# First LayerNorm of a decoder step: half of the sums moved from TensorE to GpSimd, and a fourth slab on unnormalised blocks

## The chip, the cores and the metric

The kernel runs on one core of a Trainium2 chip. The metric is the device time of one execution in microseconds, the median of several runs. The engines named below are TensorE (PE in the profile; PEld is its weight load), VectorE (DVE), ScalarE (ACT), GpSimd (POOL) and the queue that issues transfers, SyncE (SP).

## The reference, cut to what matters

One layer of a decoder is computed for 272 prompt tokens (16 learned ones in front) and 32 sample tokens. After the two token mixers and the output projection comes the part of this case:

```python
x = layer_norm(DEEPNORM_ALPHA * x + mix, ln1_g, ln1_b)      # over the 2048 channels
u = einsum('btd,de->bte', x, w_up)                          # 2048 -> 2 * 5632
c = conv_b + sum_j conv_w[j] * u_ext[:, j:j + Q]            # causal, 3 taps
gate, val = split(c, 2);  h = silu(gate) * val
x = layer_norm(DEEPNORM_ALPHA * x + h @ w_down, ln2_g, ln2_b)
```

`layer_norm` takes mean and variance of each token over its channels, so both are sums over all partitions and all sixteen channel blocks.

## The kernel before, in words

Channels lie on the 128 partitions, tokens along the free dimension; `z1` holds sixteen blocks of 128 channels. `z1q` is its part with the 290 tokens that are still needed (`NQ`). Each weight matrix is read once, in chunks of 128 x 1024 numbers (512 KB). A chunk goes through a ring of three: SP loads it into `raw`, ScalarE rounds it to `w_hi` (`hi(n)`), VectorE takes the rest `raw - w_hi` into `w_lo` (`lo(n)`, L1579), and TensorE multiplies: for each of four output tiles and each of two channel blocks the three products hi x hi, hi x lo, lo x hi (L504 to L506), 24 matmuls a chunk, into the four banks of G. `hi(n)` waits until the matmuls of chunk n - 3 are over, `lo(n)` for `hi(n)`, TensorE for `lo(n)`, and the load of chunk n for `lo(n - 3)`.

The up projection begins at chunk UP0 = 90 and has 22 slabs of eight chunks. The norm's mean and deviation are not known when it begins. So the first `YS` slabs multiply `y = ln1_g * z1`, unnormalised, split into `y_hi` (ScalarE, `scaled_high`) and `y_lo` (VectorE, `scaled_low`, L1989). Two more columns (292, `NW`) carry the products with ln1_g and ln1_b. At the end of such a slab ScalarE copies these two out (`keep_gb`), and VectorE puts the norm in: `put_norm_in` (L2115, mean times the g column minus G, which frees G; then L2119, times the reciprocal deviation in a bank of A). The later slabs multiply the normalised blocks `x_hi`, `x_lo`; each is made by `x1_scale` and `x1_rest` on VectorE (L1996, L2001) and `x1_high` on ScalarE (L1407), at the chunks that `X1_AT` lists, and in these slabs ScalarE alone frees G (`keep_up`).

The sums. `sq` holds the sixteen squares. `first_sums`, behind chunk 0 of slab 0, adds up blocks and squares with matmuls by ones, 16 and 16, four column groups in turn (L949, L955; two passes each in the profile). ScalarE copies the one partial sum out (`part_a`), VectorE the other (`part_b`). Behind chunk 1 `first_spread` (L963) adds the four groups and spreads the totals to all partitions. Then ScalarE keeps the mean (`mean_kept`), VectorE computes the variance (L2071, L2073), ScalarE the root, VectorE the reciprocal (L2077). GpSimd subtracts the mean from fifteen blocks (`centre`, L1079); after that its queue has the small copies of the convolution's context and tail (L1102, L1125). In the second norm, much later, GpSimd already adds up eleven blocks and squares (`gather`, L1090, L1094), which raises `z_gathered` and `sq_gathered`.

All order comes from the programs of the engines, each in its own queue, with semaphores between them: what stands behind a waiting instruction on the same engine waits too.

Of the kernel before, what the change touches and what calls it, by code (L numbers as in the profile page):

```python
# [10 lines left out]
T = TP + TS  # L11
# [18 lines left out]
KB = D // 128  # L30
# [10 lines left out]
UP0, NUP = 90, DFF // 256  # L41
# [6 lines left out]
M0 = META - 2  # L48
# [22 lines left out]
GATHERED = 11  # L71


YS = 3
X1_AT = {5: (0,), 6: (1,), 7: (2, 3), 8: (4,), 9: (5,), 14: (6,), 15: (7,), 16: (8, 9), 17: (10,),
         22: (11,), 23: (12,), 24: (13, 14), 25: (15,)}
HFIRST = 34


# [30 lines left out]
def layer(nc, xT, w_iq, w_ik, w_in, w_out, w_up, w_down, kT_cache, v_cache, ik_cache, pages,  # L110
# [129 lines left out]
    with ExitStack() as ctx:  # L240
# [260 lines left out]
        def _(pe):  # L501
# [442 lines left out]
            def first_sums():  # L944

                pe.wait_ge(g_free, 4 * SL_UP)
                for g in range(4):
                    for q in range(4):
                        mm = pe.matmul(A[32 * q:32 * q + 32, 1, 0:NQ], ones[:, 0:32], z1q[:, 4 * g + q, :],  # L949
                                       start=g == 0, stop=g == 3)  # L950
                mm.then_inc(part_mm, 1)
                pe.wait_ge(squared, KB)
                for g in range(4):
                    for q in range(4):
                        mm = pe.matmul(A[32 * q:32 * q + 32, 2, 0:NQ], ones[:, 0:32], sq[:, 4 * g + q, :],  # L955
                                       start=g == 0, stop=g == 3)
                mm.then_inc(part_mm, 1)

            def first_spread():
# [5 lines left out]
            def sums(z, tmp, slab, round_):  # L965

                n = z.shape[2]
                pe.wait_ge(z_gathered, GATHERED)
                pe.wait_ge(sq_gathered, GATHERED)
                pe.matmul(A[0:32, 1, 0:n], ones[:, 0:32], tmp[:, 1, :], start=True, stop=False)  # L970
                pe.matmul(A[32:64, 2, 0:n], ones[:, 0:32], tmp[:, 2, :], start=True, stop=False)
                for q in range(4):
                    pe.wait_ge(g_free, 4 * (slab + 3) + q + 1)
                    mm = pe.matmul(A[32 * q:32 * q + 32, 1, 0:n], ones[:, 0:32], z[:, 12 + q, :], start=q != 0, stop=True)
                mm.then_inc(part_mm, 1)
                for q in range(4):
                    pe.wait_ge(squared, KB * round_ + 12 + q + 1)
                    mm = pe.matmul(A[32 * q:32 * q + 32, 2, 0:n], ones[:, 0:32], tmp[:, 5 + q, :], start=q != 1, stop=True)
                mm.then_inc(part_mm, 1)
# [31 lines left out]

            for i in range(YS):
                for c in range(8):
                    if i == 0:
                        pe.wait_ge(y_low, CK * c + CK + 1)
                    chunk(UP0 + 8 * i + c, SL_UP + i, CK * c, 0, KB - 1, y_parts, NW)
                    if i == 0 and c == 0:
                        first_sums()
                    if i == 0 and c == 1:
                        first_spread()  # L1020
            for i in range(YS, NUP):
                for c in range(8):
# [19 lines left out]
        def _(pool):  # L1042
# [38 lines left out]
            def gather(z, tmp):  # L1081

                for k in range(1, 12):
                    if k < 4:
                        pool.wait_ge(shifted, 4 + k + 1)
                    else:
                        pool.wait_ge(g_free, 4 * SL_DN + k + 1)
                    if k > 1:
                        pool.wait_ge(z_gathered, k - 1)
                    pool.tensor_tensor(tmp[:, 1], z[:, 0] if k == 1 else tmp[:, 1], z[:, k], ALU.add).then_inc(z_gathered, 1)  # L1090
                    pool.wait_ge(squared, KB + k + 1)
                    if k > 1:
                        pool.wait_ge(sq_gathered, k - 1)
                    pool.tensor_tensor(tmp[:, 2], tmp[:, 5] if k == 1 else tmp[:, 2], tmp[:, 5 + k % 4],  # L1094
                                       ALU.add).then_inc(sq_gathered, 1)

            def conv_context(i):

                for a in range(2):
                    src = c_state[:, 2 * i + FB * a:2 * i + FB * a + 2, 0:16].rearrange("p j (b w) -> p j b w", w=2)  # L1100
                    dst = u_ext[:, 2 * a:2 * a + 2, PT:PT + 6 * DB].rearrange("p j (b w) -> p j b w", w=6)
                    pool.tensor_copy(dst[:, :, :, 0:2], src).then_inc(ctx_put, 1)  # L1102
# [3 lines left out]
            pool.wait_ge(v_out, 16)  # L1106
            pool.wait_ge(late_in, 96)
            conv_context(0)
            pool.wait_ge(y_low, KB + 1)
            centre(z1[:, :, M0:T], ln_a, CENTRE[0], 0)  # L1110
            for i in range(NUP):
# [25 lines left out]
        def _(act):  # L1137
# [5 lines left out]
            def hi(n):  # L1143
                m = n + RING - 1
                if RING <= m < MO:
                    act.wait_ge(lo_done, m - RING + 1)
                    act.dma_start(raw[:, slot_of(m), 0:8 * IKW if IK0 <= m < Q0 else CK * CW],
                                  weight_chunk(m)).then_inc(raw_in[slot_of(m)], 16)
                c = slot_of(n)
                width = 8 * IKW if IK0 <= n < Q0 else CK * CW  # L1150
                act.wait_ge(raw_in[c], 16 * loads(n))
                if n >= RING:
                    act.wait_ge(chunk_used, n - RING + 1)
                act.activation(w_hi[:, c, 0:width], raw[:, c, 0:width], ACT.Copy).then_inc(hi_done, 1)  # L1154
# [253 lines left out]

            def squares(g):
                if g:  # L1410
                    act.wait_ge(sq_gathered, 4 * g - 1)
                for q in range(4):
                    if g == 0:
                        act.wait_ge(shifted, 4 + q + 1)
                    else:
                        act.wait_ge(g_free, 4 * (SL_DN + g) + q + 1)
                    act.activation(ln_b[:, 5 + q], z2[:, 4 * g + q], ACT.Square).then_inc(squared, 1)
# [26 lines left out]
                    act.activation(tiny[:, 14:15], tiny[:, 15:16], ACT.Sqrt)  # L1444
            first_squares(3)
            scaled_high(3)
            hi(UP0 + 2)
            hi(UP0 + 3)
            act.wait_ge(part_mm, 1)
            act.activation(ln_a[:, 3], A[:, 1, 0:NQ], ACT.Copy).then_inc(part_a, 1)  # L1450
            hi(UP0 + 4)
            act.wait_ge(total_mm, 1)
            act.activation(ln_a[:, 0], A[:, 3, 0:NQ], ACT.Copy, scale=1.0 / (32 * D)).then_inc(mean_kept, 1)
            act.wait_ge(var_done, 1)
            act.activation(ln_a[:, 2], ln_a[:, 1], ACT.Sqrt, bias=tiny[:, 15:16]).then_inc(sd_done, 1)
            for c in range(5, 10):
                for k in X1_AT[c]:
                    x1_high(k)
                hi(UP0 + c)

            def keep_gb(i):

# [96 lines left out]
        def _(dve):  # L1559
# [503 lines left out]
            lo(UP0 + 2)  # L2063
            for k in range(12, 16):
                scaled_low(k)
            lo(UP0 + 3)
            dve.wait_ge(part_mm, 2)
            dve.tensor_copy(ln_a[:, 4], A[:, 2, 0:NQ]).then_inc(part_b, 1)
            lo(UP0 + 4)
            dve.wait_ge(mean_kept, 1)  # L2070
            then(dve.tensor_tensor(ln_a[:, 1], ln_a[:, 0], ln_a[:, 0], ALU.mult))  # L2071
            dve.wait_ge(total_mm, 2)
# [13 lines left out]
                for k in X1_AT.get(c + 1, ()):  # L2086
                    x1_scale(k)

            x1_next(4)
            for c in range(5, 10):  # L2090
                x1_next(c)
                x1_blocks(c)
                lo(UP0 + c)

            def tap(i, j, w):

# [197 lines left out]
```

## Time and profile before

| what | value |
|---|---|
| median of 3 runs | 1319.18 us (1318.65 to 1321.47) |
| profiled execution, its time | 1318.55 us |
| its span, first to last instruction | 1316.9 us |
| TensorE busy | 1292.8 us, 98% |
| VectorE / ScalarE / GpSimd busy | 60% / 46% / 14% |
| mean granted TensorE clock | 0.996 |

Busy time says which engine is the candidate; the chain of waits says whether it sets the end. Lists in order of time show a start, a duration, the engine, the line, the tiles as out<-in and the shape; in brackets stands the idle time before it and what ended it. Durations of matmuls overlap, since they are pipelined; their starts are what counts. Neighbouring instructions of one line may be merged into one row, with a count.

### The profile page before, as it was taken

How to read it: one execution, taken by the hardware profiler on the slowest of the kernel's cores; microseconds unless marked ns; L12 is line 12 of the kernel's file. 1: busy time of each engine (PE TensorE's matmuls, PEld its weight loads, DVE VectorE, ACT ScalarE, POOL GpSimd, SP SyncE). 2: the span in 40 equal slices, each digit the busy share in tenths (PEclk: the TensorE clock that was granted, in tenths of full speed). 3: DMA queues.
4: the chain of work that ended last, by engine and by line, in shares of the span. 5: the costliest groups of instructions: out<-in, count | busy, mean ns of one | idle time of the engine just before them, and what ended most of it. 6: DMA issues, size and time to landing. Idle time of an engine off the chain costs nothing.

```text
span 1316.9 us, 25359 instructions
## 1 busy us (share of the span) xinstructions
PE 1292.8 (98%) x9672; PEld 1206.5 (92%) x9672; DVE 789.4 (60%) x1303; ACT 600.3 (46%) x979; POOL 189.4 (14%) x303
## 2 busy tenths in 40 slices
PE   9999999999999999999999999999999999999995
PEld 9988777776669999999999999999999999999995
DVE  5658877774437798765565566556556545443434
ACT  4443322343334566654554564455456333333434
POOL 4510000013210030110010001001000500120202
PEclk9999999999999999999999999999999999999998
DMA  9878899989977455555555555555555655555552
GB/s 283 236 212 298 306 379 363 275 288 354 363 279 257 140 156 164 157 172 167 166 154 175 164 157 172 167 167 153 175 164 156 201 163 161 171 162 163 164 171 72
DMA packets 98988, 271.50 MB, mean 206 GB/s; under 512 B 13129, under 2 KB 21394, under 8 KB 98738
## 3 DMA queue, kind: packets, MB, share of 16 engines
q1 hardware_dynamic: 82978, 221.86, 54.7%
q10 hardware_dynamic: 8464, 28.88, 6.6%
q0 software_dynamic: 7424, 19.15, 4.2%
q8 instruction: 76, 1.25, 0.4%
q14 instruction: 46, 0.38, 0.1%
HBM read 264.66 MB, written 5.18 MB: 205 GB/s over the span
## 4 chain that ended last, share of the span: by engine, by line
PE 93%; DVE 3%; DMA 2%; issue 1%; ACT 1%; SPq 0%; ACTq 0%; DVEq 0%
PE G L504 28%; PE G L505 28%; PE G L506 27%; PE A L857 2%; PE A L672 2%; DMA k_ring<-in_kT_cache 1%; DMA raw<-in_w_iq 1%; PE A L772 1%; DVE w_lo L1579 1%; PE A L688 0%; DVE z L1985 0%; PE A L785 0%; ACT w_hi L1154 0%; PE A L599 0%; PE A L829 0%
## 5 line engine op out<-in xcount | busy, mean ns | idle before, releaser
L1579 DVE TENSOR_TENSOR w_lo<-raw,w_hi 128x1024 fp32r<-128x1024 f32 x353 | 436.0, 1235 | 384.4 <-ACT w_hi L1154 383.4
L1154 ACT ACTIVATE w_hi<-raw 128x1024 fp32r<-128x1024 f32 x353 | 372.7, 1056 | 487.9 <-PE G L506 439.9
L504 PE MATMUL G<-x_hi,w_hi 128*128 128x290 f32 (+1 forms) x1664 | 499.6, 300 | 2.6 <-DVE w_lo L1579 1.5
L505 PE MATMUL G<-x_lo,w_hi 128*128 128x290 f32 (+1 forms) x1664 | 494.4, 297 | 0.0
L506 PE MATMUL G<-x_hi,w_lo 128*128 128x290 f32 (+1 forms) x1664 | 491.3, 295 | 0.0
L504 PEld LDWEIGHTS G<-x_hi,w_hi 128*128 128x128 f32 x1664 | 312.3, 188 | 10.7 <-issue 9.5
L505 PEld LDWEIGHTS G<-x_lo,w_hi 128*128 128x128 f32 x1664 | 313.8, 189 | 0.2
L506 PEld LDWEIGHTS G<-x_hi,w_lo 128*128 128x128 f32 x1664 | 312.0, 188 | 0.0
L504 PE MATMUL G<-h_hi,w_hi 128*128 128x288 f32 x704 | 208.6, 296 | 0.0
L505 PE MATMUL G<-h_lo,w_hi 128*128 128x288 f32 x704 | 207.7, 295 | 0.0
L506 PE MATMUL G<-h_hi,w_lo 128*128 128x288 f32 x704 | 207.0, 294 | 0.0
L506 PEld LDWEIGHTS G<-h_hi,w_lo 128*128 128x128 f32 x704 | 132.6, 188 | 0.0
L505 PEld LDWEIGHTS G<-h_lo,w_hi 128*128 128x128 f32 x704 | 132.2, 188 | 0.1
L504 PEld LDWEIGHTS G<-h_hi,w_hi 128*128 128x128 f32 x704 | 131.9, 187 | 0.1
L2098 DVE SCALAR_TENSOR_TENSOR conv<-u_ext,cp_sb,conv 128x304 f32<-128x304 f32 x176 | 90.2, 533 | 38.5 <-ACT conv L1499 35.3
L1125 POOL COPY c_state<-u_ext 128x36 f32<-128x36 f32 x44 | 13.2, 300 | 371.6 <-ACT u_ext L1485 329.0
L1102 POOL COPY u_ext<-c_state 128x32 f32<-128x32 f32 x44 | 36.4, 857 | 168.5 <-DVE conv L2098 123.2
L504 PE MATMUL G<-y_hi,w_hi 128*128 128x292 f32 x192 | 57.5, 299 | 0.5 <-DVE conv L2115 0.5
L505 PE MATMUL G<-y_lo,w_hi 128*128 128x292 f32 x192 | 56.9, 296 | 0.0
L506 PE MATMUL G<-y_hi,w_lo 128*128 128x292 f32 x192 | 56.8, 296 | 0.0
L1499 ACT ACTIVATE conv<-u_ext,cp_sb 128x304 f32<-128x304 f32 x88 | 51.4, 635 | 0.0
L504 PE MATMUL G<-m_hi,w_hi 128*128 128x290 f32 x128 | 40.3, 315 | 0.0
(339 smaller groups left out, 1359.9 us busy)
## 6 DMA issues: line engine op xcount, KB each, us to landing
raw<-in_w_up SPq DMA_DIRECT2D x176, 512.0 KB, 3.6
raw<-in_w_down SPq DMA_DIRECT2D x88, 512.0 KB, 3.6
k_ring<-in_kT_cache SPq DMA_DIRECT2D x128, 256.0 KB, 4.8
raw<-in_w_in ACTq DMA_DIRECT2D x48, 512.0 KB, 5.0
raw<-in_w_out SPq DMA_DIRECT2D x32, 512.0 KB, 6.3
v_ring_x<-in_v_cache SPq DMA_DIRECT2D x32, 256.0 KB, 5.3
v_ring_x<-in_v_cache POOLq DMA_DIRECT2D x28, 256.0 KB, 6.2
v_ring_p<-in_v_cache SPq DMA_DIRECT2D x20, 256.0 KB, 5.3
```

Source lines behind the costliest of these rows:

```text
L504: pe.matmul(out, hi, xh, start=start, stop=False)
L505: pe.matmul(out, hi, xl, start=False, stop=False)
L506: return pe.matmul(out, lo, xh, start=False, stop=stop)
L672: mm = pe.matmul(A[32 * h:32 * h + 32, bank, :], q_pad[:, b, 2 * h:2 * h + 2, :], k_ring[:, slot:slot + UNIT, 128 * h:128 * h + 128], star ...
L772: mm = pe.matmul(A[0:rows, 0, col:col + keys], q_t[:, n, t0:t0 + rows], k_t[:, n // 2, 0:keys], start=True, stop=True)
L857: mm = pe.matmul(A[32 * i:32 * i + 32, 2, :], p_tok[:, b // 4, b % 4, UNIT * u + i, :], value_slot(w, i), start=u == 0, stop=u == 3)
L1102: pool.tensor_copy(dst[:, :, :, 0:2], src).then_inc(ctx_put, 1)
L1125: pool.tensor_copy(dst, src[:, :, :, 0:2]).then_inc(tail_put, 1)
L1154: act.activation(w_hi[:, c, 0:width], raw[:, c, 0:width], ACT.Copy).then_inc(hi_done, 1)
L1499: act.activation(conv[:, j, 0:UO], u_ext[:, j, 0:UO], ACT.Identity, scale=cp_sb[:, t, 0:1], bias=cp_sb[:, t, 3:4]).then_inc(conv_a, 1)
L1579: dve.tensor_tensor(w_lo[:, c, 0:width], raw[:, c, 0:width], w_hi[:, c, 0:width].bitcast(f32), ALU.subtract).then_inc(lo_done, 1)
L2098: return dve.scalar_tensor_tensor(out=conv[:, j, 0:UO], in0=u_ext[:, j, w:w + UO], scalar=cp_sb[:, t, w:w + 1], in1=conv[:, j, 0:UO], op0= ...
```

## The change

- `first_sums` moves from behind chunk 0 to behind chunk 4 of slab 0, `first_spread` from behind chunk 1 to behind chunk 5.
- Before it, GpSimd adds up blocks 0 to 8 into `ln_a[:, 1]` and squares 0 to 8 into `ln_a[:, 2]`: eight additions each, one after the other, each waiting for the one before. They start when G's last eviction of the output projection is done and stand in GpSimd's queue between the first context copies and `centre`.
- TensorE then sums the collected block and blocks 9 to 15: 8 matmuls instead of 16, and the same for the squares, each set behind a wait for GpSimd's eighth addition.
- `YS` is 4: four slabs work on unnormalised blocks. The x1 blocks are made later, beside slabs 0, 1 and 2, at the chunks of the new `X1_AT`.
- ScalarE's and VectorE's queues follow: `hi` and `lo` of chunks 2 to 7 stand before the waits for the partial sums, those of chunk 8 between partial sums and mean, those of chunk 9 behind root and reciprocal.
- The later waits on `z_gathered` and `sq_gathered` count eight more.

```diff
-YS = 3
-X1_AT = {5: (0,), 6: (1,), 7: (2, 3), 8: (4,), 9: (5,), 14: (6,), 15: (7,), 16: (8, 9), 17: (10,),
-         22: (11,), 23: (12,), 24: (13, 14), 25: (15,)}
+YS = 4
+X1_AT = {14: (0,), 15: (1,), 16: (2, 3), 17: (4,), 22: (5,), 23: (6,), 24: (7, 8), 25: (9,),
+         30: (10,), 31: (11,), 32: (12, 13), 33: (14, 15)}
+FIRST_GATHERED = 8
...
             def first_sums():
 
                 pe.wait_ge(g_free, 4 * SL_UP)
-                for g in range(4):
-                    for q in range(4):
-                        mm = pe.matmul(A[32 * q:32 * q + 32, 1, 0:NQ], ones[:, 0:32], z1q[:, 4 * g + q, :],
-                                       start=g == 0, stop=g == 3)
+                pe.wait_ge(z_gathered, FIRST_GATHERED)
+                for k in range(8, 16):
+                    q = 32 * (k % 4)
+                    mm = pe.matmul(A[q:q + 32, 1, 0:NQ], ones[:, 0:32], ln_a[:, 1] if k == 8 else z1q[:, k, :],
+                                   start=k < 12, stop=k >= 12)
                 mm.then_inc(part_mm, 1)
...
-                    if i == 0 and c == 0:
+                    if i == 0 and c == 4:
                         first_sums()
-                    if i == 0 and c == 1:
+                    if i == 0 and c == 5:
                         first_spread()
...
             conv_context(0)
+            pool.wait_ge(g_free, 4 * SL_UP)
+            z1q = z1[:, :, M0:T]
+            for src, acc, done in ((z1q, 1, z_gathered), (sq, 2, sq_gathered)):
+                pool.wait_ge(squared, FIRST_GATHERED + 1)
+                for k in range(1, FIRST_GATHERED + 1):
+                    if k > 1:
+                        pool.wait_ge(done, k - 1)
+                    pool.tensor_tensor(ln_a[:, acc], src[:, 0] if k == 1 else ln_a[:, acc], src[:, k], ALU.add).then_inc(done, 1)
             pool.wait_ge(y_low, KB + 1)
             centre(z1[:, :, M0:T], ln_a, CENTRE[0], 0)
...
-            hi(UP0 + 2)
-            hi(UP0 + 3)
+            for c in range(2, 8):
+                hi(UP0 + c)
             act.wait_ge(part_mm, 1)
             act.activation(ln_a[:, 3], A[:, 1, 0:NQ], ACT.Copy).then_inc(part_a, 1)
-            hi(UP0 + 4)
+            hi(UP0 + 8)
...
-            for c in range(5, 10):
-                for k in X1_AT[c]:
-                    x1_high(k)
-                hi(UP0 + c)
+            hi(UP0 + 9)
...
-            lo(UP0 + 3)
+            for c in range(3, 8):
+                lo(UP0 + c)
             dve.wait_ge(part_mm, 2)
             dve.tensor_copy(ln_a[:, 4], A[:, 2, 0:NQ]).then_inc(part_b, 1)
-            lo(UP0 + 4)
+            lo(UP0 + 8)
...
-            x1_next(4)
-            for c in range(5, 10):
-                x1_next(c)
-                x1_blocks(c)
-                lo(UP0 + c)
+            lo(UP0 + 9)
```

## Rows read from the trace of the kernel before

**Rows 1.** The page's part 4: share of the chain that ended last, by engine
```profile
PE 93%; DVE 3%; DMA 2%; issue 1%; ACT 1%; SPq 0%; ACTq 0%; DVEq 0%
```

**Rows 2.** Matmuls in order of time: start us, duration us, engine, line, op, tiles
```profile
449.07 2.16 PE L949 MATMUL A<-z,ones 128*32 128x290 f32 x32
451.05 2.14 PE L955 MATMUL A<-sq,ones 128*32 128x290 f32 x32
453.12 0.40 PE L504 MATMUL G<-y_hi,w_hi 128*128 128x292 f32 x1
...
456.46 1.14 PE L963 MATMUL A<-ln_a,ones 128*128 128x290 f32 x4
457.22 0.51 PE L504 MATMUL G<-y_hi,w_hi 128*128 128x292 f32 x1
```

**Rows 3.** Stretches: us; busy us of PE, PEld, DVE, ACT, POOL; clock, DMA, GB/s
```profile
449.00:453.10 4.10, 4.10 (x66) 1.98 (x64) 3.30 (x6) 2.13 (x3) 0.00 (x0) 1.00 0.26 49
502.90:528.60 25.70, 25.70 (x194) 25.70 (x193) 22.17 (x38) 17.05 (x32) 1.45 (x4) 1.00 0.57 164
```

**Rows 4.** Weight loads in order of time, the first of slabs 1 to 4
```profile
477.27 0.19 PEld L504 LDWEIGHTS G<-y_hi,w_hi 128*128 128x128 f32 x1 [0.67 <-DVE w_lo L1579]
502.99 0.19 PEld L504 LDWEIGHTS G<-y_hi,w_hi 128*128 128x128 f32 x1
528.70 0.19 PEld L504 LDWEIGHTS G<-x_hi,w_hi 128*128 128x128 f32 x1
554.28 0.19 PEld L504 LDWEIGHTS G<-x_hi,w_hi 128*128 128x128 f32 x1
```

**Rows 5.** VectorE in order of time
```profile
445.08 1.55 DVE L2059 TENSOR_TENSOR z<-G,z 128x290 f32<-128x290 f32 x4
446.66 1.81 DVE L1989 SCALAR_TENSOR_TENSOR y_lo<-z,ln_sb,y_hi 128x290 fp32r<-128x290 f32 x4
449.80 1.22 DVE L1579 TENSOR_TENSOR w_lo<-raw,w_hi 128x1024 fp32r<-128x1024 f32 x1 [1.32 <-ACT w_hi L1154]
461.08 1.97 DVE L2077 RECIPROCAL A<-ln_a 128x290 f32<-128x290 f32 x1 [0.29 <-ACT ln_a L1455]
476.65 1.78 DVE L2115 SCALAR_TENSOR_TENSOR conv<-ln_a,w_gb,G 128x290 f32<-128x290 f32 x4
```

**Rows 6.** GpSimd: `centre` in order of time; additions by line, ns least/median/most
```profile
458.23 13.86 POOL L1079 TENSOR_TENSOR z<-z,ln_a 128x290 f32<-128x290 f32 x15 [36.93 <-ACT ln_a L1453]
...
L1079 POOL TENSOR_TENSOR z<-z,ln_a x15: 692/914/1680, 458.2 to 471.2; 128x290 f32<-128x290 f32 x15
...
L1090 POOL TENSOR_TENSOR ln_b<-ln_b,z x10: 801/806/1782, 1127.7 to 1246.9; 128x288 f32<-128x288 f32 x10
```

**Rows 7.** VectorE and GpSimd beside each other, single instructions in order of time
```profile
464.21 0.75 DVE L2001 SCALAR_TENSOR_TENSOR x_lo<-z,ln_sb,x_hi 128x290 fp32r<-128x290 f32 x1 [0.18 <-ACT x_hi L1407]
470.12 0.53 DVE L2001 SCALAR_TENSOR_TENSOR x_lo<-z,ln_sb,x_hi 128x290 fp32r<-128x290 f32 x1
470.29 0.92 POOL L1079 TENSOR_TENSOR z<-z,ln_a 128x290 f32<-128x290 f32 x1
470.57 0.96 DVE L2001 SCALAR_TENSOR_TENSOR x_lo<-z,ln_sb,x_hi 128x290 fp32r<-128x290 f32 x1
471.17 0.91 POOL L1079 TENSOR_TENSOR z<-z,ln_a 128x290 f32<-128x290 f32 x1
471.45 1.72 DVE L1579 TENSOR_TENSOR w_lo<-raw,w_hi 128x1024 fp32r<-128x1024 f32 x1
```

**Rows 8.** The same two engines in the second norm
```profile
1177.04 1.40 DVE L1579 TENSOR_TENSOR w_lo<-raw,w_hi 128x1024 fp32r<-128x1024 f32 x1 [1.89 <-ACT w_hi L1154]
1177.32 1.78 POOL L1094 TENSOR_TENSOR ln_b<-ln_b 128x288 f32<-128x288 f32 x1
```

**Rows 9.** ScalarE: `hi` of chunk 4, behind chunk 1
```profile
456.72 1.06 ACT L1154 ACTIVATE w_hi<-raw 128x1024 fp32r<-128x1024 f32 x1 [5.00 <-PE G L506]
```

**Rows 10.** The page's part 6: issues, KB each, median us to landing
```profile
raw<-in_w_up SPq DMA_DIRECT2D x176, 512.0 KB, 3.6
```

More of the change, by code:

```diff
@@ L946, in first_sums @@
                 pe.wait_ge(g_free, 4 * SL_UP)
-                for g in range(4):
-                    for q in range(4):
-                        mm = pe.matmul(A[32 * q:32 * q + 32, 1, 0:NQ], ones[:, 0:32], z1q[:, 4 * g + q, :],
-                                       start=g == 0, stop=g == 3)
-                mm.then_inc(part_mm, 1)
[L952 to L956, printed above, removed]
+                pe.wait_ge(z_gathered, FIRST_GATHERED)
[3 more added lines that the diff above has]
+                                   start=k < 12, stop=k >= 12)
+                mm.then_inc(part_mm, 1)
+                pe.wait_ge(sq_gathered, FIRST_GATHERED)
+                for k in range(8, 16):
+                    q = 32 * (k % 4)
+                    mm = pe.matmul(A[q:q + 32, 2, 0:NQ], ones[:, 0:32], ln_a[:, 2] if k == 8 else sq[:, k, :],
+                                   start=k < 12, stop=k >= 12)
                 mm.then_inc(part_mm, 1)
@@ L967, in sums @@
                 n = z.shape[2]
-                pe.wait_ge(z_gathered, GATHERED)
-                pe.wait_ge(sq_gathered, GATHERED)
+                pe.wait_ge(z_gathered, FIRST_GATHERED + GATHERED)
+                pe.wait_ge(sq_gathered, FIRST_GATHERED + GATHERED)
                 pe.matmul(A[0:32, 1, 0:n], ones[:, 0:32], tmp[:, 1, :], start=True, stop=False)
@@ L1088, in gather @@
                     if k > 1:
-                        pool.wait_ge(z_gathered, k - 1)
+                        pool.wait_ge(z_gathered, FIRST_GATHERED + k - 1)
                     pool.tensor_tensor(tmp[:, 1], z[:, 0] if k == 1 else tmp[:, 1], z[:, k], ALU.add).then_inc(z_gathered, 1)
@@ L1092, in gather @@
                     if k > 1:
-                        pool.wait_ge(sq_gathered, k - 1)
+                        pool.wait_ge(sq_gathered, FIRST_GATHERED + k - 1)
                     pool.tensor_tensor(tmp[:, 2], tmp[:, 5] if k == 1 else tmp[:, 2], tmp[:, 5 + k % 4],
@@ L1410, in squares @@
                 if g:
-                    act.wait_ge(sq_gathered, 4 * g - 1)
+                    act.wait_ge(sq_gathered, FIRST_GATHERED + 4 * g - 1)
                 for q in range(4):
```

## Prediction

> **What bounds the kernel now.** I read the chain of waits first. TensorE holds nearly the whole chain [rows 1], so a change is worth only what it takes out of TensorE's order of work, or puts into it. The table by stretch then says where, around the first norm, TensorE isn't in its weight matmuls. Three places matter, and a fourth is a test of cover:
> - The 32 sums of `first_sums` stand alone on TensorE from 449.07 to 453.12, which is 4.05 us [rows 2]; the stretch has 1.98 us of weight loads in 4.10 us [rows 3].
> - `first_spread` takes 456.46 to 457.22, 0.76 us [rows 2].
> - At the start of slab 1 the weight load idles 0.67 us [rows 4]; that is `put_norm_in(0)` freeing G, behind VectorE's queue [rows 5].
> - In slab 2 (502.9 to 528.6) TensorE is busy all 25.70 us while VectorE is busy 22.17 us with the x1 blocks and the put-in of the norm [rows 3].
>
> Chunk length: slab 2 runs 502.99 to 528.70, 25.71 us, or 3.21 us per chunk; the first normalised slab 528.70 to 554.28, 25.58 us [rows 4].
>
> **The sum, against the profiled execution: 1318.55 us (span 1316.9 and 1.65 around it).** That is 0.63 us below the median of the runs, 1319.18, so I carry the difference over to the median.
>
> **1. The sums taken away.** 16 of 32 matmuls of one kind go; half of 4.05 is **-2.03**. Their order over the four column groups stays, so I see no reason for a price other than a half.
>
> **2. GpSimd's sixteen adds, the main unknown.** They start when the last evictions of the output projection are done: 445.08 + 1.55 = 446.63, say 446.78 [rows 5]. An add of this width takes 0.69 us alone in `centre` (the least of 15) and 0.80 us in the later `gather` [rows 6]; here each waits for the one before, which no row shows, so 0.70 to 0.90 from start to start (not less, for an add can't start before the one before has ended). That alone would give 16 x 0.75 = 12.0 us, done at 458.8, and TensorE would ask only after chunk 4. But VectorE and GpSimd get in each other's way. At 470.12 a subtraction with both inputs in SBUF ends at 470.65; the GpSimd add that began at 470.29 takes 0.92 and ends 0.56 after it; VectorE's next one, 0.96 where the one before took 0.53, ends 0.32 after the add; the next add takes 0.91; the following `lo`, 1.72 against the 1.22 at 449.80, ends 1.08 after that add [rows 5, 7]. So they take turns: a small subtraction and an add cost 0.88 together, a `lo` and an add 1.64.
>
> If each held the other off for its whole length, a small subtraction ((1.81 - 0.52) / 3 = 0.43 from start to start at 446.66 [rows 5]) and an add of 0.70 would cost 1.13; at 470 they cost 0.88, and the sum goes by that. The Trainium skill, SBUF — State Buffer, section SBUF: two separate sides, has the longer price: a port pair shared by the two engines is locked by whoever starts first, for its whole instruction. By that rule the result would be the slow rival below; the trace shows the turns, but shorter.
>
> VectorE's queue in that window is eight `scaled_low` (both inputs in SBUF) and the `lo` of chunks 2 to 7. Before, GpSimd was idle there. Taking turns:
> - first subtraction alone to 447.18, three pairs to 449.82, then add and `lo(UP0+2)` to 451.46 (was 451.02; TensorE wants it at 452.28, no stall);
> - add, then four more pairs to 454.98; add and `lo(UP0+3)`: 454.98 + 1.64 = 456.62.
>
> Without the sums TensorE has finished chunk 2 at 449.07 + 2 x 3.21 = 455.49 and waits for that `lo`: 456.74 with 0.12 to be seen, a **stall of 1.25 us**. What the old 4.05 us had hidden is thus uncovered. By then nine adds are done. Two further pairs with `lo` 4 and 5 end at 458.26 and 459.90, twelve adds at 460.46, and the last four, with `lo(UP0+6)` waiting for chunk 3's end between them, end near 464.6. TensorE ends chunk 4 at 456.74 + 6.41 = 463.15, needs 1.1 for the sums of the blocks, and asks for the squares at 464.25: **0.45 us more**. Together **+1.7**. Bounds: 0 if VectorE isn't held; with the 0.66 us by which the `gather` add ends after a `lo` (1177.32 + 1.78 = 1179.10 against 1177.04 + 1.40 = 1178.44 [rows 8]), 3.0, or 4.3 if the last add also falls behind `lo(UP0+7)`. I take the low value because its rows have the same tile `z` and width.
>
> **3. The start of slab 1.** Mean and deviation now come three chunks before the slab's end, not seven. Count from the end of chunk 5 as from 456.46 before: `hi` follows at 0.26 [rows 9] and ends at 1.32, `lo(UP0+8)` at 1.35, the reciprocal ends at 461.08 + 1.97 - 456.46 = 6.59 [rows 5]. Behind it stands `lo(UP0+9)`, and GpSimd's `centre`, 13.86 us from 1.77 on [rows 6], runs beside it: half an add (0.33) and 1.08, so it ends at 7.95. `put_norm_in(0)` starts at 7.87 and TensorE 0.62 later, as from 476.65 to 477.27 [rows 4, 5]: 8.49. TensorE is there at 0.76 + 2 x 3.21 = 7.18. Stall 1.31 instead of 0.67: **+0.6**, bounds 0.35 to 0.9 by where in an add the `lo` falls.
>
> **4. The fourth slab.** 25.71 instead of 25.58: **+0.13**; two columns more and the wait for VectorE at its end.
>
> **5. Put at nothing.** The x1 blocks move to slabs 0 to 2: slab 2 has the same work beside it with no idle TensorE [rows 3]; without that cover each block costs 1 us of VectorE. GpSimd's queue has no DMA left here; the adds stand ahead of `centre`, which starts some 13 us later, and ahead of slab 0's two tail copies, wanted only by `keep_up(1)` a slab later. The waits for `part_mm` move behind the `hi` and `lo` of chunk 7; behind them stand `hi` and `lo` of chunk 8, which need chunk 5 anyway. SP's queue: the load of chunk 6 waits for `lo(UP0+3)`, 456.6, and lands 3.6 us later at 460.2 [rows 10], when chunk 3 has just ended (459.95): covered with no margin.
>
> Sum: -2.03 + 1.7 + 0.6 + 0.13 = **+0.4 us**: 1318.95 for the profiled execution, **1319.6** on the median. For this kernel about 0.2%, 2.6 us, can be told from no change, so the forecast is no measurable change.
>
> **The rivals.**
> - **VectorE held up longer (slower).** If a pair costs the full 1.13, `lo(UP0+3)` comes at 458.8, chunk 3 stalls 3.4, and the last add falls behind `lo(UP0+7)`: 5.6 together, -2.03 + 5.6 + 0.73 = +4.3, 1323.5. With the 0.66 rows it begins at +3.0, 1322.2. It decides from the point where the sixteenth add is not done before `lo(UP0+7)` starts, some 463.2 to 465. For it: the add's chain and the 0.80 rows; against it: the pair of 0.88 at 470.
> - **VectorE not held up.** GpSimd's chained adds leave gaps, and if VectorE always gets in there, the 1.7 goes to 0: -1.3, 1317.9. For it: no row has chained adds, so the size of their gaps is open; against it: the subtractions at 464.21 and 470.57 are both longer beside GpSimd [rows 7].
> - **All of the gain (faster).** In addition the start of slab 1 loses its stall: -2.03 + 0.13 - 0.67 = -2.6, 1316.6. Against it: seven VectorE operations in a row after `first_spread`.
> - That the change doesn't do what it says isn't open: the counts of matmuls and adds are fixed.
>
> **How the numbers follow.** Forecast 0.60 (own range 1319.2 to 1320.9), slow rival 0.14, VectorE not held up 0.20, all of the gain 0.06. The range runs from 1317.8 to 1322.2: it leaves out the full gain and most of the slow rival. Slower by over 0.2% (above 1321.8): 0.13; faster (below 1316.5): 0.05; within: 0.82.
>
> **What would show it.** Right: TensorE's idle before chunk 3, put down to `w_lo`, of 1.2 us; a short wait for GpSimd in the middle of the sums; `scaled_low` at 0.9 us a piece; sums of about 2 us; 1.3 us idle at slab 1; later slabs unchanged. Wrong: chunk 3 not late (step 2's turns), a wait for the squares above 1.5 us (the price of a chained add), or a stall in slabs 2 and 3 (step 5).

## The result, and the profile after

| | before | after |
|---|---|---|
| median, 20 runs each | 1319.67 us (1317.73 to 1322.35) | 1322.37 us (1320.30 to 1324.94) |
| ratio of after to before | | 1.0018, 95% interval 1.0011 to 1.0024 |
| profiled execution, its span | 1318.55, 1316.9 us | 1323.9, 1322.1 us |
| GpSimd busy | 14% | 16% |

By the ratio the changed kernel is 2.4 us slower (0.18% of 1319.67); the two medians lie 2.70 apart (0.20%). That is just at the 0.2% that the prediction called no measurable change, but the interval leaves out 1, so with this many runs the sign is plain, and 2.4 is not the +0.4 of the sum.

The two profiled executions differ by more, 5.2 us of span. Half of that lies ahead of the change. In order of time, the first weight load of slab 0 and the first of slab 5, of before and then of after:

```profile
445.65 0.19 PEld L504 LDWEIGHTS G<-y_hi,w_hi 128*128 128x128 f32 x1 [0.21 <-issue]
579.88 0.19 PEld L504 LDWEIGHTS G<-x_hi,w_hi 128*128 128x128 f32 x1
```
```profile
448.27 0.19 PEld L505 LDWEIGHTS G<-y_hi,w_hi 128*128 128x128 f32 x1 [0.21 <-issue]
482.34 0.19 PEld L505 LDWEIGHTS G<-y_hi,w_hi 128*128 128x128 f32 x1 [1.17 <-DVE w_lo L1586]
508.08 0.19 PEld L505 LDWEIGHTS G<-y_hi,w_hi 128*128 128x128 f32 x1
533.81 0.19 PEld L505 LDWEIGHTS G<-y_hi,w_hi 128*128 128x128 f32 x1
559.54 0.19 PEld L505 LDWEIGHTS G<-x_hi,w_hi 128*128 128x128 f32 x1
585.12 0.19 PEld L505 LDWEIGHTS G<-x_hi,w_hi 128*128 128x128 f32 x1
```

Slab 0 begins 2.62 us later in this execution, with the same program up to there; in all the kernels below its start lies between 444.37 and 448.32. The early stretches show a part of it: from 10 to 20 us the granted clock was 0.83 here and 1.00 in before, and at 36 us the same instructions of ScalarE start 1.5 us later. The rest appears by 65 us, at a full clock, and is not explained. So everything below is read from the start of slab 0 to the start of slab 5: 134.23 us before, 136.85 after, **+2.62**, which agrees with the +2.4 of the ratio and the +2.70 of the medians. Slab 0 alone went from 31.62 to 34.07; slabs 1 to 3 take 25.74, 25.73 and 25.73 (before 25.72, 25.71 and 25.58 [rows 4]).

Within slab 0, from the first weight load of one chunk to that of the next (work that stands behind a chunk counts to it):

| chunk | 0 | 1 | 2 | 3 | 4 | 5 | 6 | 7 |
|---|---|---|---|---|---|---|---|---|
| before | 7.47 | 4.07 | 3.33 | 3.20 | 3.21 | 3.22 | 3.19 | 3.92 |
| after | 3.16 | 3.24 | 5.60 | 4.73 | 5.52 | 4.08 | 3.31 | 4.44 |

The sums moved from chunk 0 to chunk 4 and halved; behind chunk 2 stands an idle time; chunk 3, with nothing else in it, takes 4.73 us; and chunk 7 ends with the late start of slab 1. TensorE in order of time, around chunk 3 and in the sums:

```profile
457.89 0.30 PE L507 MATMUL G<-y_hi,w_lo 128*128 128x292 f32 x1
460.29 0.38 PE L505 MATMUL G<-y_hi,w_hi 128*128 128x292 f32 x1 [2.10 <-DVE w_lo L1586]
...
460.81 0.45 PE L505 MATMUL G<-y_hi,w_hi 128*128 128x292 f32 x1
461.06 0.44 PE L506 MATMUL G<-y_lo,w_hi 128*128 128x292 f32 x1
...
464.18 0.30 PE L507 MATMUL G<-y_hi,w_lo 128*128 128x292 f32 x1
...
468.43 0.43 PE L951 MATMUL A<-ln_a,ones 128*32 128x290 f32 x1
...
469.43 0.41 PE L957 MATMUL A<-ln_a,ones 128*32 128x290 f32 x1
...
470.52 0.40 PE L505 MATMUL G<-y_hi,w_hi 128*128 128x292 f32 x1
```

Idle 2.10 us for `w_lo`; then the matmuls start 0.245 us apart instead of 0.134, until 464.18; the sums begin with no wait between blocks and squares and take 468.43 to 470.52. The same place by stretches (columns as in [rows 3]; the one before the last is the DMA share, the one before that the granted clock):

```profile
458.00:460.20 2.20, 0.19 (x2) 0.00 (x0) 2.20 (x3) 1.06 (x1) 2.12 (x3) 1.00 0.00 0
460.30:463.40 3.10, 3.10 (x14) 3.10 (x15) 3.10 (x2) 0.00 (x0) 2.94 (x3) 0.56 0.65 172
463.40:465.00 1.60, 1.60 (x12) 1.60 (x11) 0.13 (x1) 0.00 (x0) 1.49 (x2) 0.78 0.87 230
```

In this execution the clock was 1.00 through the idle time, fell to the lower level, 1.2 GHz, right after TensorE had resumed (0.56 on the mean of the stretch), and was back at 2.4 GHz by 464.2. Nothing of before in this part shows less than 1.00 [rows 3].

VectorE and then GpSimd in order of time:

```profile
449.29 3.49 DVE L1996 SCALAR_TENSOR_TENSOR y_lo<-z,ln_sb,y_hi 128x290 fp32r<-128x290 f32 x4
452.70 1.84 DVE L1586 TENSOR_TENSOR w_lo<-raw,w_hi 128x1024 fp32r<-128x1024 f32 x1
454.46 4.04 DVE L1996 SCALAR_TENSOR_TENSOR y_lo<-z,ln_sb,y_hi 128x290 fp32r<-128x290 f32 x4
458.43 5.10 DVE L1586 TENSOR_TENSOR w_lo<-raw,w_hi 128x1024 fp32r<-128x1024 f32 x3
...
449.34 1.14 POOL L1118 TENSOR_TENSOR ln_a<-z 128x290 f32<-128x290 f32 x1 [24.10 <-DVE z L2066]
450.56 7.63 POOL L1118 TENSOR_TENSOR ln_a<-ln_a,z 128x290 f32<-128x290 f32 x7
458.15 0.91 POOL L1118 TENSOR_TENSOR ln_a<-sq 128x290 f32<-128x290 f32 x1
459.14 9.25 POOL L1118 TENSOR_TENSOR ln_a<-ln_a,sq 128x290 f32<-128x290 f32 x7
```

GpSimd's additions by form (ns, least/median/most, then first and last start):

```profile
L1118 POOL TENSOR_TENSOR ln_a<-ln_a,z x7: 903/914/1676, 450.6 to 457.3; 128x290 f32<-128x290 f32 x7
L1118 POOL TENSOR_TENSOR ln_a<-ln_a,sq x7: 702/1564/1670, 459.1 to 466.7; 128x290 f32<-128x290 f32 x7
```

Four subtractions take 4.0 us here (454.46 to 458.43, 0.99 a piece) and took 1.81 alone [rows 5]; the `lo` between them 1.84 instead of 1.22 [rows 5]. The turns are there, and those with the blocks' additions are longer than in [rows 7]. The last addition ends at 459.14 + 9.25 = 468.39, just before the sums.

### The profile page after: what moved, and what is told of

It reads as the page before. It is cut to its first block, busy times and chain, and to the rows that moved or that the text cites. A ratio compares the mean times of both kernels' runs of the same rounds, so it can differ in the third digit from the quotient of the medians.

```text
span 1322.1 us, 25330 instructions
## 1 busy us (share of the span) xinstructions
PE 1295.0 (98%) x9640; PEld 1209.4 (91%) x9640; DVE 796.7 (60%) x1311; ACT 602.2 (46%) x983; POOL 207.2 (16%) x319
## 3 DMA queue, kind: packets, MB, share of 16 engines
q8 instruction: 76, 1.25, 0.4%
## 4 chain that ended last, share of the span: by engine, by line
PE 91%; DVE 4%; DMA 2%; issue 1%; ACT 1%; SPq 1%; ACTq 0%; DVEq 0%
PE G L505 28%; PE G L506 27%; PE G L507 27%; PE A L858 2%; PE A L673 2%; DMA k_ring<-in_kT_cache 2%; DVE w_lo L1586 1%; PE A L773 1%; DVE y_lo L1996 1%; PE A L689 0%; DMA raw<-in_w_iq 0%; DVE z L1992 0%; PE A L786 0%; ACT w_hi L1164 0%; SPq L333 0%
## 5 line engine op out<-in xcount | busy, mean ns | idle before, releaser
L505 PE MATMUL G<-x_hi,w_hi 128*128 128x290 f32 (+1 forms) x1600 | 481.3, 301 | 3.1 <-DVE w_lo L1586 2.1
L506 PE MATMUL G<-x_lo,w_hi 128*128 128x290 f32 (+1 forms) x1600 | 476.2, 298 | 0.0
L507 PE MATMUL G<-x_hi,w_lo 128*128 128x290 f32 (+1 forms) x1600 | 473.2, 296 | 0.0
L505 PEld LDWEIGHTS G<-x_hi,w_hi 128*128 128x128 f32 x1600 | 300.8, 188 | 11.0 <-issue 9.8
L506 PEld LDWEIGHTS G<-x_lo,w_hi 128*128 128x128 f32 x1600 | 302.5, 189 | 0.2
L507 PEld LDWEIGHTS G<-x_hi,w_lo 128*128 128x128 f32 x1600 | 300.7, 188 | 0.0
L505 PE MATMUL G<-y_hi,w_hi 128*128 128x292 f32 x256 | 77.3, 302 | 3.1 <-DVE w_lo L1586 2.1
L506 PE MATMUL G<-y_lo,w_hi 128*128 128x292 f32 x256 | 76.6, 299 | 0.0
L507 PE MATMUL G<-y_hi,w_lo 128*128 128x292 f32 x256 | 76.4, 299 | 0.0
L505 PEld LDWEIGHTS G<-y_hi,w_hi 128*128 128x128 f32 x256 | 48.8, 191 | 4.2 <-issue 3.0
```

The source lines that it names most:

```text
L505: pe.matmul(out, hi, xh, start=start, stop=False)
L506: pe.matmul(out, hi, xl, start=False, stop=False)
L507: return pe.matmul(out, lo, xh, start=False, stop=stop)
```

## The experiments

My theory after the result: (a) the idle time before chunk 3 is VectorE's queue, held up by GpSimd's additions; (b) it was longer than forecast because the additions of the blocks cost VectorE more than those of `centre`, by where in SBUF their inputs lie; (c) the slow chunk 3 is the clock, which fell because TensorE had stood idle; (d) the late slab 1 is VectorE's queue too. Rivals: the load of the chunk's weights or another transfer (against a), the chain of the additions as such (against b), work of other engines beside chunk 3 (against c), the deviation's own chain (against d). Differences are to the kernel before, from slab 0's start to slab 5's (134.23), with the recorded ratio of the runs and its interval behind them. Each +us is one profiled execution against one; where a difference is small, the ratio decides whether it is clear of the noise.

### The collecting rows exchanged

```diff
-            for src, acc, done in ((z1q, 1, z_gathered), (sq, 2, sq_gathered)):
+            for src, acc, done in ((z1q, 2, z_gathered), (sq, 1, sq_gathered)):
```
(`first_sums` reads the rows accordingly.)

> The two running sums change places: the blocks' sum goes to row 2 of ln_a, the squares' to row 1. In every row so far an add whose two inputs lie alike in steps of 16 bytes ends 0.67 us after the VectorE operation that held it off, and takes 0.80 alone; one whose inputs lie 8 bytes apart in these steps 0.56 and 0.69 (centre). Theory of position: the eight adds of the blocks fall to the second kind, a small subtraction and an add cost 0.88 instead of 0.99, TensorE's wait before chunk 3 falls from 2.3 us to about 1.4, and the time falls by 0.9 us against the changed kernel (by up to 2.4 if chunk 3 then also runs at the full clock). Rival (what costs more is that each add waits for the one before): nothing changes, pairs stay at 0.99, wait 2.3 us.

Measured: +0.84 us; ratio 1.0002 (0.9990 to 1.0013). Slab 0 took 32.28; chunk 2 4.79 instead of 5.60, chunk 3 3.18, chunk 4 6.09. VectorE in order of time:

```profile
451.43 3.58 DVE L1996 SCALAR_TENSOR_TENSOR y_lo<-z,ln_sb,y_hi 128x290 fp32r<-128x290 f32 x4
```

The additions of the blocks by form, and then two of the waits (us in total, times, longest):

```profile
L1118 POOL TENSOR_TENSOR ln_a<-ln_a,z x7: 795/797/1560, 447.9 to 453.9; 128x290 f32<-128x290 f32 x7
```
```profile
PE G L505 <- DVE w_lo L1586: 1.3, 1, 1.3
PE A L957 <- POOL ln_a L1118: 0.4, 1, 0.4
```

Four subtractions now take 3.5 us (451.43 to 454.94), 0.88 a piece, additions 0.80 instead of 0.91. TensorE idles 1.3 us before chunk 3 (1.55 counted from chunk to chunk, 4.79 - 3.24) and 0.4 for the squares, and the clock does not fall. With this one exchange the profile is close to the one that the prediction drew (1.25 and 0.45), and 1.8 us of slab 0's 34.07 are gone. That a row decides is shown; what about the row is the ninth experiment's question.

### Additions of one column

```diff
-                    pool.tensor_tensor(ln_a[:, acc], ... src[:, k], ALU.add).then_inc(done, 1)
+                    pool.tensor_tensor(ln_a[:, acc, 0:1], ... src[:, k, 0:1], ALU.add).then_inc(done, 1)
```
GpSimd's sixteen instructions stay, one column wide, and TensorE sums blocks and squares 8 to 15 only; blocks and squares 0 to 7 are left out of the norm.

> GpSimd's sixteen adds cover one column instead of 290, and TensorE sums blocks and squares 8 to 15 only, so blocks and squares 0 to 7 are left out of mean and variance; waits, queues and matmul count stay those of the changed kernel. Theory of turns (the stall before chunk 3 comes from GpSimd holding VectorE off): no idle before chunk 3, scaled_low back at 0.43 us from start to start, chunk 3 in 3.2 us at clock 1.00, slab 0 at about 34.1 - 2.4 - 1.5 = 30.2 us against 31.6 before, total 1.3 us below the kernel before (ratio 0.999). Rival (it comes from the new order of VectorE's and ScalarE's queues or the sums' new place): the idle of 2.3 us stays, total as the changed kernel, +2.6 us.

Measured: -1.18 us; ratio 0.9987 (0.9978 to 0.9996). Chunks 2 and 3 take 3.23 and 3.20, slab 0 30.19. So the idle time and the slow chunk both hang on the width of the additions; a load, the new order of the queues by itself or the number of instructions doesn't make them. That is what (a) says; that they come by way of VectorE's queue, the fifth experiment shows.

### TensorE kept at work through the idle time

```diff
+                    if i == 0 and c == 2:
+                        for _ in range(14):
+                            pe.matmul(A[:, 3, 0:128], ones[:], ones[:], start=True, stop=True)
```
Fourteen matmuls of ones, into a bank that is overwritten later, are added behind chunk 2.

> Fourteen matmuls of ones by ones into an unused bank stand between chunks 2 and 3 of slab 0, where TensorE idles 2.3 us in the changed kernel; nothing reads them. Theory of idle time (chunk 3 took 4.73 us instead of 3.2 because the granted clock fell to its half behind TensorE's idle time): the stretch of chunk 3 is at clock 1.00, chunk 3 takes 3.2 us, then TensorE is early at the squares and waits there some 0.7 us; net 0.8 us less than the changed kernel. Rival (the clock falls for another reason, as once at 24 us in the same profile): chunk 3 is slow all the same, total unchanged or longer by what the fourteen overrun.

Measured: +1.88 us; ratio 1.0012 (1.0003 to 1.0020). The filler and the first matmul of chunk 3, in order of time, and then the two stretches:

```profile
458.09 3.29 PE L1021 MATMUL A<-ones 128*128 128x128 f32 x28
461.13 0.38 PE L505 MATMUL G<-y_hi,w_hi 128*128 128x292 f32 x1
```
```profile
457.80:461.20 3.40, 3.40 (x33) 3.40 (x31) 3.40 (x3) 1.06 (x1) 3.24 (x4) 1.00 0.04 4
461.20:464.40 3.20, 3.20 (x26) 3.20 (x25) 2.38 (x2) 0.00 (x0) 3.04 (x3) 1.00 0.79 212
```

`w_lo` came as late as in the changed kernel, and GpSimd and DMA are as busy beside chunk 3 as there (VectorE less, 2.38 of 3.20 us); but the clock stays at 1.00 and chunk 3 takes 3.18 instead of 4.73. That speaks for (c), TensorE's own idle time; what is left of the rival, VectorE beside it, falls with the fifth experiment.

The first microseconds of every execution hold the same trial once more, far from the change: there TensorE also waits for a `w_lo`. From the kernel before, and then from the changed one:

```profile
11.05 0.37 PE L504 MATMUL G<-x_hi,w_hi 128*128 128x290 f32 x1 [1.50 <-DVE w_lo L1579]
12.52 0.37 PE L505 MATMUL G<-x_hi,w_hi 128*128 128x290 f32 x1 [2.15 <-DVE w_lo L1586]
```

In seven of the eleven executions this wait was 0.6 to 1.6 us, and the clock from 10 to 20 us was 1.00. In the other four it was 2.15 (the changed kernel), 2.71 (the filler), 2.1 (the fourth experiment) and 2.2 us (the ninth), and the clock there was 0.83, 0.66, 0.83 and 0.83. So the other fall of the changed kernel's execution, which the expectation puts at 24 us and which lies at 13.5 to 17, is no evidence for another reason: it follows an idle time of the same length.

The filler overran the gap by 0.8 us (chunk 2 6.38 against 5.60), so as a remedy it gives back half of what it saves.

### All 32 sums on TensorE, at the new place

`first_sums` sums sixteen and sixteen behind chunk 4; GpSimd's additions are left away; the rest of the change stays.

> All 32 sums are TensorE's again, behind chunk 4, and GpSimd adds nothing; the rest of the change stays (fourth slab, order of the queues). Theory: no idle before chunk 3, sums 4.1 us as before, start of slab 1 idle 1.2 us instead of 0.7, fourth slab +0.15: total +0.7 us against the kernel before. Rival (the place of the sums alone costs the stall): idle of 2 us before chunk 3, and the total at +4 us or more.

Measured: +0.64 us; ratio 1.0002 (0.9993 to 1.0011). Chunks 2 and 3 take 3.23 and 3.20, chunk 4 with the sums 7.48, chunk 7 4.45. Without GpSimd's part the change costs the later start of slab 1 (+0.52) and the fourth slab (+0.13), as expected.

### `lo` of chunks 2 to 5 ahead of the subtractions

```diff
-            for k in range(8, 12):
-                scaled_low(k)
-            lo(UP0 + 2)
-            for k in range(12, 16):
-                scaled_low(k)
-            for c in range(3, 8):
-                lo(UP0 + c)
+            for c, blocks in ((0, (8, 9)), (2, ()), (3, (10, 11)), (4, (12, 13)), (5, (14, 15)), (6, ()), (7, ())):
+                if c:
+                    lo(UP0 + c)
+                for k in blocks:
+                    scaled_low(k)
```

> The changed kernel with VectorE's queue in another order: lo of chunk 2 ahead of subtractions 10 to 15, which follow in pairs behind lo of chunks 3, 4 and 5. Theory (turns: pair of subtraction and add 0.99, lo and add 1.64): no stall before chunk 3 and no slow chunk 3, 3.2 from its start to the next chunk's (5.60 and 4.73 in the changed kernel become 3.2 and 3.2); the squares, for which the subtractions now come later, are not waited for less: they start later on TensorE's clock only by the pace of GpSimd's adds, so about 3.9 us of wait appear between the sums of the blocks and those of the squares, some 9.4 us from chunk 4's start to chunk 5's; if TensorE's clock falls behind that idle time as it did before chunk 3, chunk 5 takes 1.5 us more. Slab 0 at 34.1 to 35.6, +2.5 to +4.0 against the kernel before, ratio 1.002 to 1.003. Rival (the stall before chunk 3 is not VectorE's queue but GpSimd's adds as such, or the load): the stall stays at 2.3 before chunk 3 and the wait for the squares at 0.

Measured: +4.23 us; ratio 1.0032 (1.0020 to 1.0044). Chunks 2 and 3 take 3.23 and 3.20: the idle time before chunk 3 was the order of VectorE's queue. It comes back, larger, in front of the squares (TensorE in order of time; then stretches):

```profile
467.71 0.69 PE L957 MATMUL A<-ln_a,ones 128*32 128x290 f32 x1 [3.78 <-POOL ln_a L1118]
```
```profile
462.60:467.70 5.10, 1.33 (x18) 0.42 (x16) 3.62 (x3) 1.47 (x2) 4.81 (x4) 0.99 0.62 191
467.70:471.00 3.30, 3.29 (x21) 1.80 (x22) 0.46 (x1) 0.00 (x0) 0.00 (x0) 0.50 0.47 158
```

The clock falls here too, in the squares (2.09 us, 467.71 to 469.80, instead of 1.09) and the start of chunk 5, where VectorE and GpSimd do next to nothing: the fall follows the idle time wherever it stands. The expectation had put its 1.5 us into chunk 5; they came as 1.0 in the squares and 0.5 in chunk 5, and the whole is a little above the expected +2.5 to +4.0. GpSimd's additions end at 467.66 in this execution, 21.2 us after slab 0's start; in the changed kernel it was 20.1. The idle time before chunk 3 had thus hidden a second limit, the pace of sixteen additions against VectorE.

### The fourth slab alone, on the kernel before

`YS = 4` and the new `X1_AT`; sums, queues of `hi` and `lo`, and GpSimd as before.

> The kernel before with the fourth slab on unnormalised blocks and the new places of the x1 blocks alone; sums and their place as before. My step 4 and 5: slab 3 25.73 instead of 25.58, everything else as before, slab 0 31.6, stall at slab 1's start 0.67 or, without x1 blocks in chunks 5 to 9, less: +0.15 us or, with that stall gone, -0.5; ratio 0.9996 to 1.0002. Rival (the x1 blocks beside slabs 1 and 2, where VectorE also puts the norm in, delay a w_lo): an idle time of TensorE over 0.3 us in slabs 1 to 3, +0.5 us or more.

Measured: -0.48 us; ratio 0.9989 (0.9979 to 0.9999). Slabs 1 to 3 take 25.74, 25.73 and 25.73; slab 0 takes 30.96, because slab 1 starts with no idle time. VectorE and the weight load there:

```profile
473.56 1.23 DVE L1577 TENSOR_TENSOR w_lo<-raw,w_hi 128x1024 fp32r<-128x1024 f32 x1 [1.56 <-ACT w_hi L1154]
474.70 1.79 DVE L2110 SCALAR_TENSOR_TENSOR conv<-ln_a,w_gb,G 128x290 f32<-128x290 f32 x4
...
475.33 0.19 PEld L504 LDWEIGHTS G<-y_hi,w_hi 128*128 128x128 f32 x1
```

VectorE waits 1.56 us for ScalarE ahead of the last `lo`. In before there was no gap: three operations of the x1 blocks among the last `lo` (the last of them shown) had pushed the put-in to 476.65 [rows 5]:

```profile
475.09 0.50 DVE L2001 SCALAR_TENSOR_TENSOR x_lo<-z,ln_sb,x_hi 128x290 fp32r<-128x290 f32 x1
475.52 1.21 DVE L1579 TENSOR_TENSOR w_lo<-raw,w_hi 128x1024 fp32r<-128x1024 f32 x1
```

So the 0.67 us of [rows 4] belonged to the x1 blocks, and moving them out of slab 0 is worth more than the 0.15 that the fourth slab costs.

### `lo` of chunk 9 behind the freeing of G

```diff
-            lo(UP0 + 9)
...
                 (in put_norm_in, behind the four steps that free G)
+                if i == 0:
+                    lo(UP0 + 9)
```

> The changed kernel with lo of chunk 9 moved behind the four steps of put_norm_in(0) that free G. Theory (slab 1's late start is VectorE's queue: lo of chunk 9, lengthened by GpSimd's centre, stands ahead of the freeing of G): the stall of 1.2 us before slab 1 goes to 0 to 0.2, chunk 7 to slab 1 3.2 to 3.4 instead of 4.44, slab 0 33.0 instead of 34.1 if the rest stays, -1.0 to -1.2 against the changed kernel. Rival (the reciprocal deviation, not the queue, or lo of chunk 9 itself, wanted a chunk later, sets the start): the stall stays or comes back one chunk later as 0.5 to 1.0 us.

Measured: +1.37 us; ratio 1.0010 (1.0000 to 1.0019). VectorE and the first weight load of slab 1:

```profile
475.45 1.98 DVE L2085 RECIPROCAL A<-ln_a 128x290 f32<-128x290 f32 x1 [0.30 <-ACT ln_a L1465]
477.47 1.80 DVE L2117 SCALAR_TENSOR_TENSOR conv<-ln_a,w_gb,G 128x290 f32<-128x290 f32 x4
...
478.10 0.19 PEld L505 LDWEIGHTS G<-y_hi,w_hi 128*128 128x128 f32 x1
```

Chunk 7 takes 3.23 instead of 4.44, and nothing comes back a chunk later (chunk 8 3.19, chunk 9 3.24). (d) holds. Chunk 3 again took 4.73 us, at a clock of 0.50 in its first 3.1 us, behind an idle time of 2.06.

### The four mendings together

Rows exchanged, `lo` ahead as in the fifth experiment, `lo` of chunk 9 behind; and GpSimd collects squares 0 to 6 only, so that TensorE takes ten matmuls for the squares instead of eight.

> The changed kernel with four things together: the two collecting rows exchanged (sums of blocks in row 2, of squares in row 1), VectorE's order of the fifth experiment, lo of chunk 9 behind the freeing of G, and GpSimd collecting squares 0 to 6 only (TensorE takes 10 instead of 8 matmuls for them). Theory: no stall before chunk 3, no wait for the squares above 0.2, no stall before slab 1: slab 0 at 29.2, that is -1.9 for sums, -0.7 at slab 1, and +0.15 in slab 3, together -2.4 us against the kernel before, ratio 0.998. Rival (the adds still come too late, since the subtractions are spread and GpSimd yields to each lo): a wait for the squares of 1 to 2 us, ratio 0.999 to 1.000.

Measured: -1.98 us; ratio 0.9987 (0.9978 to 0.9996). TensorE in the sums, and the first weight load of slab 1, in order of time:

```profile
464.43 0.41 PE L958 MATMUL A<-sq,ones 128*32 128x290 f32 x2
464.69 0.41 PE L958 MATMUL A<-ln_a,ones 128*32 128x290 f32 x1
...
466.01 0.40 PE L506 MATMUL G<-y_hi,w_hi 128*128 128x292 f32 x1
...
476.62 0.19 PEld L506 LDWEIGHTS G<-y_hi,w_hi 128*128 128x128 f32 x1
```

No idle time before chunk 3, for the squares, or at slab 1. Slab 0 takes 29.50 us where 29.2 was expected; the rest is in the squares, where ten matmuls take 1.58 us (464.43 to 466.01) and not 10/8 of 1.09, 1.36. The passes start in rounds of four, one for each column group, 0.245 us apart. Ten matmuls are twenty passes, six for two of the groups and four for the other two; that makes six rounds, and the last two hold only two passes each (they start at 465.42 and 465.66, as far apart as full ones):

```profile
465.66 0.42 PE L958 MATMUL A<-sq,ones 128*32 128x290 f32 x2
```

This version is faster than both kernels: 1318.05 us against 1320.24 in the same comparison, and by the two ratios the changed kernel takes 1.0018 / 0.9987 = 1.003 times its time. From the fourth slab alone (0.9989) the ratios can't tell it; that it gains 1.5 us more rests on the two traces (-1.98 and -0.48).

### The rows 8 bytes further apart

```diff
-    ln_a = put("ln_a", [128, 5, NQ], f32, r4 + KB * NW * 4)
+    ln_a = put("ln_a", [128, 5, NW], f32, r4 + KB * NW * 4)[:, :, 0:NQ]
```

> The changed kernel with the rows of ln_a 1168 instead of 1160 bytes apart (two unused columns behind each), so that row 1, in which the blocks are collected, begins at a multiple of 16 bytes instead of 8 past one; rows, order and everything else stay. The blocks z lie 8 past a multiple of 16 throughout; the squares alternate. Theory (an addition is slower where both inputs have the same offset modulo 16, not because of the row's number): the additions of the blocks beside a subtraction fall from 0.90 to 0.80, subtractions from 0.99 to 0.88 apart, the stall before chunk 3 to 1.5 us and chunk 3 runs at the full clock; the squares, in row 2 as before, keep their pattern; slab 0 at 32.0 to 32.5 instead of 34.1, ratio 1.000 to 1.001. Rival (something else in the first experiment, the row's number or which sum is collected where): additions at 0.90, stall 2.3, a slow chunk 3, slab 0 at 34.1.

Measured: +0.99 us; ratio 1.0011 (1.0002 to 1.0020). GpSimd's additions by form, as above:

```profile
L1118 POOL TENSOR_TENSOR ln_a<-ln_a,z x7: 795/798/1561, 449.0 to 455.1; 128x290 f32<-128x290 f32 x7
```

Row, order and program are those of the changed kernel; only the row's offset is another. The blocks' additions fall to 0.80, the idle time before chunk 3 to 1.3 us, chunk 3 takes 3.23 and slab 0 32.44. So (b) is the offset and not the row's number: in these additions two inputs with the same offset modulo 16 bytes cost 0.11 us more a piece than two that differ by 8. Why the chip does so is open, and other offsets were not tried.

## Why the prediction was right or wrong

It held as a verdict, no change by its own bound, but only just and partly by luck: +2.4 lies beyond the +1.7 at which its own range for the forecast ended (1320.9). Most of its steps held; the sum missed by about 2 us, because one term was mis-sized and one cost was not in it.

- **Step 1, the sums:** 4.05 to 2.09 us, -1.96; forecast -2.03. Right.
- **Step 2, the turns.** The chain of reasons held: idle time before chunk 3, put down to `w_lo`, none before. Its size was wrong: 1.25 forecast, 2.36 measured (5.60 against 3.24 from chunk to chunk; 2.10 of it shows as idle time). The failing step is the price of a pair, 0.88, taken from `centre` because it works on the same tile `z` at the same width [rows 7]. The pair cost 0.99. Of the nine additions ahead of that `lo` seven add a block to the collecting row, and 7 x 0.11 = 0.8 is most of the miss; the exchanged rows gave back as much (5.60 - 4.79 = 0.81). Of the other 0.3, 0.2 is that TensorE had finished chunk 2 earlier than forecast (454.66 + 3.24 is 9.63 us after slab 0's start, forecast 455.49, 9.84), 0.1 that the `lo` was still later (11.07 us after it with the rows exchanged, forecast 10.97). The other row at hand, the 0.66 us of [rows 8] that I kept as a bound, was the right one. The criterion by which I chose, tile and width, isn't what decides: `centre` subtracts a row that begins at another offset than `z`, the additions collected in a row at the same one. Where the offset was changed alone, the idle time was 1.3 (1.55 from chunk to chunk), and the wait for the squares, forecast as 0.45, was 0.5. (By the prediction's own times that wait is 464.6 - 464.25 = 0.35; the other 0.1 isn't written out there.)
- **The wait for the squares** was 0 in the changed kernel. The additions ended 20.1 us after slab 0's start, 1.2 later than forecast (464.6 - 445.65), but TensorE came 2.6 later, by the longer idle time and the slow chunk.
- **Not in the sum: the clock.** Chunk 3 took 4.73 instead of 3.20, +1.53. I gave an idle time of TensorE the price of its length and nothing more; the one forecast, 1.25 us, would in fact have cost nothing more, as the exchanged rows show (1.3 us idle, chunk 3 3.18). The longer one did (2.1 us).
- **Step 3, the start of slab 1:** forecast 1.31 us of idle time, measured 1.17; +0.5 against +0.6. The reason was right as well, as `lo` of chunk 9 showed. What the step didn't see is that the old 0.67 was the x1 blocks' and leaves with them; net it came out the same.
- **Step 4, the fourth slab:** +0.15 against +0.13.
- **Step 5:** chunk 6 came in time with no margin, as forecast (chunk 5 to 6 has no idle time but the spread), and slabs 1 to 3 hold no idle time. "Nothing" for the x1 blocks was wrong by 0.67 us in favour of the change.

Together -1.96 + 2.36 + 1.53 + 0.52 + 0.15 = +2.6, the measured difference.

**The rivals.** "VectorE held up longer" had the mechanism of what happened, and its lower price, +3.0 by the 0.66 rows, is near the +2.62, by chance: its second half, the last additions falling behind `lo(UP0+7)` so that TensorE waits, didn't happen in the changed kernel. The clock took that place, which no rival had, with nearly the same price. With `lo` ahead TensorE did wait for the last additions, 3.78 us. The gaps between chained additions, on which "VectorE not held up" rested, are 0.08 us (449.34 + 1.14 to 450.56), and no operation of VectorE fits into one (the subtractions take 0.43 alone).

The Trainium skill, SBUF — State Buffer, section SBUF: two separate sides, has a lock on the shared port pair for the whole instruction; by it a pair would take 1.13 or more, an estimate from 0.43 and 0.70. No run shows that: pairs took 0.88 and 0.99. Rule and measurement agree in the direction, VectorE and GpSimd holding each other up, and differ in the length; the measurement decides.

The Trainium skill, TensorE: Matmul & The Clock Gate, section Why this matters for your kernels, warns of idle gaps between bursts of matmuls. The trace agrees that a gap lowers the clock and differs in the length: gaps of 2.06 to 3.78 us did so here, all but the longest shorter than the gap that the section names, and gaps of up to 1.6 didn't; the measurement decides. What happens between 1.6 and 2.06 no run shows.

## What to carry to other kernels

Work that is moved from the bounding engine to an idle one is paid for by the engine that the idle one slows down once it works (here VectorE, whose subtractions went from 0.43 to 0.99 us a piece beside GpSimd): price that neighbour's queue, not the idle engine, and look which of its results is wanted first. Taking work off TensorE uncovers what that work had hidden; an idle time of some 2 us there cost 1.5 us more than its length (and one of 3.78 no more than that), so an order without gaps is worth more than the shortest sum. And a change of several parts should be priced part by part on the chip: here the part that seemed a cost (the fourth slab, with the x1 blocks moved) was the one that gained.

## What the runs showed of the hardware that had not been expected

- The offset of GpSimd's inputs. Three additions of squares in the changed kernel, while VectorE stands idle; row 2 begins at a multiple of 16 bytes, squares 5 and 7 begin 8 past one, square 6 doesn't:

```profile
464.27 0.70 POOL L1118 TENSOR_TENSOR ln_a<-ln_a,sq 128x290 f32<-128x290 f32 x1
465.05 0.81 POOL L1118 TENSOR_TENSOR ln_a<-ln_a,sq 128x290 f32<-128x290 f32 x1
465.94 0.70 POOL L1118 TENSOR_TENSOR ln_a<-ln_a,sq 128x290 f32<-128x290 f32 x1
```

  Beside a subtraction of VectorE the same difference shows as 0.91 and 0.80, and as 0.99 and 0.88 for the pair.
- TensorE's clock can be full through an idle time and fall to 1.2 GHz only when work has resumed: in the changed kernel between 460.64 and 460.81, behind a start at 460.29. That delay isn't fixed. With `lo` of chunk 9 behind, the clock had fallen when chunk 3 began, and its first matmul took 0.58 us instead of 0.38 (460.29 above):

```profile
457.27 0.58 PE L505 MATMUL G<-y_hi,w_hi 128*128 128x292 f32 x1 [2.06 <-DVE w_lo L1586]
```

- The sums of 32 columns go in rounds of four passes, one for each column group, 0.245 us apart; in the one kernel where two rounds held only two passes, they took as long as full ones (1.58 us for ten matmuls).
